# SyncE issues the late modulation loads, the own projections come in six full chunks, and silu and own copies go to ScalarE

### What is the reference?

```python
m = silu(c) @ w_ada + b_ada                  # 6 vectors of 2048: sh1, sc1, gt1, sh2, sc2, gt2 (also for c_ctx)
p = modulate(x, sh1, sc1) @ w_in[l]          # w_in is 2048 x 8192: qd kd vd qh zf zb ih gh, 1024 columns each
qh = silu(qh)
logf = log(lb + (1 - lb) * sigmoid(z)); k = (1 - lb) * sigmoid(-z)      # for zf and for zb
o_da = rms_norm(softmax(q1 k1) v - lam * softmax(q2 k2) v)              # q, k after rope, keys also of the context
o_hg = rms_norm(scan(q, k, logf, ih) + scan of the flipped) * silu(gh)
y = concatenate([o_da, o_hg]) @ w_out
h = layer_norm(ALPHA * h + gt1 * y)
ff = square(relu(modulate(h, sh2, sc2) @ w_ff1)) @ w_ff2
return layer_norm(ALPHA * h + gt2 * ff)
```

### Which lines change?

The issue of the 128 late w_ada loads goes from ScalarE to SyncE, which puts them in its fixed order among the weight loads: load t + 2 after sum t. The turns are spread otherwise: one at nearly every slot, none doubled, and four at own chunks of heads 2 to 7. The own weights of heads 1 to 7 come in six chunks of 1024 columns in place of eight of 768, which cuts some products at a tile's border (20 products of 128 to 384 columns for each of the two parts, in place of 16 of 384), and at most one own chunk follows a stripe, but for two after the fifth. TensorE turns the own products at slot 11 and not 10. ScalarE takes the own products from PSUM, computes silu's factor with two exponentials and a logarithm, and copies the own columns of gates and keys; VectorE's part of this, its copies that only gave a signal, and the wait and clearing ahead of the intra levels are gone. In the 16 slab steps SyncE issues a step's row and slab loads ahead of its weight load, and not behind it. In the diff "..." marks what is left out.

```diff
 XST = 4
 RING_A, RING_B = 3, 5
 
-AFTER_FIRST = (1, 1, 3, 3, 3, 4, 4, 4)
-AFTER = (0, 0, 1, 1, 2, 3, 3, 4)
+
+BLOCKS_OWN = 3 * KT
+OWN_CHUNKS = BLOCKS_OWN // CK
+AFTER_FIRST = (1, 1, 3, 3, 4, 4)
+AFTER = (0, 1, 2, 3, 4, 4)
 
 FIRST = [("own", 0), ("own", 1), ("own", 2), ("own", 3), ("stripe", 0), ("stripe", 2)]
 FIRST += [("own", 4), ("own", 5), ("own", 6), ("own", 7), ("stripe", 1), ("stripe", 3)]
...
         for kind, c in FIRST + stripes[4:] if h == 0 else LAST if h == HEADS - 1 else stripes:
             order.append((kind, h, c))
             if kind == "stripe" and h + 1 < HEADS:
-                order += [("own", h + 1, i) for i in range(SMALL) if after[i] == c]
+                order += [("own", h + 1, i) for i in range(OWN_CHUNKS) if after[i] == c]
     return order
 
 
...
 ADA_TURNS = 128
 
 
-ADA_FIRST = {6: 1, 7: 1, 8: 1, 10: 1, 11: 1}
-ADA_HEAD = {0: 1, 1: 1, 2: 1, 3: 1, 4: 2, 5: 2, 6: 2, 7: 1, 8: 1, 9: 1, 10: 1, 11: 1}
-ADA_LAST = {0: 1, 1: 1, 2: 1, 3: 1, 4: 2, 5: 1, 7: 1, 8: 1}
+ADA_FIRST = (6, 7, 8, 9, 10, 11)
+ADA_HEAD = (0, 1, 3, 4, 5, 6, 7, 8, 9, 10, 11)
+ADA_OWN = (2, 3, 4, 5)
+ADA_LAST = (0, 1, 2, 3, 4, 5, 7, 8)
 ADA_STEPS = {m: 1 + m % 2 for m in range(KT, 2 * KT)}
 
 
 def ada_turns(h, e):
 
-    return (ADA_FIRST if h == 0 else ADA_LAST if h == HEADS - 1 else ADA_HEAD).get(e, 0)
-
-
-assert sum(ada_turns(h, e) for h in range(HEADS) for e in range(EVENTS)) + sum(ADA_STEPS.values()) == ADA_TURNS
+    return (ADA_FIRST if h == 0 else ADA_LAST if h == HEADS - 1 else ADA_HEAD).count(e)
+
+
+def ada_own(h, i):
+
+    return int(h > 1 and i in ADA_OWN)
+
+
+assert sum(ada_turns(h, e) for h in range(HEADS) for e in range(EVENTS)) + sum(ada_own(h, i) for h in range(HEADS) for i in range(OWN_CHUNKS)) + sum(ADA_STEPS.values()) == ADA_TURNS
 
 X_MOD, X_HI, X_LO = 4, (6, 8, 10, 12), (7, 9, 11, 13)
 
...
 
                 sp.wait_ge(S["ada0_lo"], 2 * (t - 3))
                 sp.dma_start(adar[t % 4][:, :, :], wada_early[t]).then_inc(S[f"ada0_loaded{t % 4}"], 16)
-            for n in range(EARLY, A_CHUNKS):
+            for n in range(EARLY, EARLY + IN_PLACE + RAW_A):
                 if n < EARLY + IN_PLACE:
 
                     sp.wait_ge(S["ada0_lo"], HALVES - 6 + 2 * ((n - EARLY) // 2))
-                elif n < EARLY + IN_PLACE + RAW_A:
+                else:
                     sp.wait_ge(S["lo_ready"], n - IN_PLACE - RAW_A + 1)
-                else:
-                    sp.wait_ge(S["lo_ready"], n - RAW_A + 1)
                 load(n)
+
+            turns = iter(range(ADA_TURNS))
+
+            def ada_load(t):
+
+                sp.dma_start(adab[t % 2][:, :], wada_late[t]).then_inc(S[f"ada_loaded{t % 2}"], 16)
+
+            def ada_next():
+
+                t = next(turns)
+                if t + 2 < ADA_TURNS:
+                    sp.wait_ge(S["ada_summed"], t + 1)
+                    ada_load(t + 2)
+
+            sp.wait_ge(S["silrow_full"], 1)
+            for t in range(2):
+                ada_load(t)
+            for n in range(STARTED, A_CHUNKS):
+                for m in splits(n):
+                    if EARLY + IN_PLACE + RAW_A <= m + RAW_A < A_CHUNKS:
+                        sp.wait_ge(S["lo_ready"], m + 1)
+                        load(m + RAW_A)
+                kind, h, c = ORDER[n]
+                if kind == "own":
+                    if ada_own(h, c):
+                        ada_next()
+                    continue
+                for e in slots_of(h, c):
+                    for _ in range(ada_turns(h, e)):
+                        ada_next()
 
             def values_load(i):
 
...
                 if m == 12:
                     slab_load(14)
                     slab_load(15)
-                values_load(m + 2)
                 if m + 2 < KT:
                     rows_load(m + 2)
                 if m + 4 < 14:
                     slab_load(m + 4)
+                values_load(m + 2)
             for m in range(KT):
                 if m + 2 < KT:
                     values_load(KT + m + 2)
+                for _ in range(ADA_STEPS[KT + m]):
+                    ada_next()
                 for i in range(IN_SLABS + IN_LATE):
                     if rawb_after(i) == m + 1:
                         sp.wait_ge(S["y_full"], KT + m + 1)
...
                 chunk_ready(n)
                 if i == 0 and h > 0:
                     pe.wait_ge(S["qb_free"], h)
-                for kk in range(2):
-                    t = 2 * i + kk
+                first, count = (2 * 3 * i, 2 * 3) if h == 0 else (CK * i, CK)
+                for t in range(first // 3, (first + count - 1) // 3 + 1):
                     if h == 0:
                         pe.wait_ge(S["x_ready"], t + 1)
+                    b0, b1 = max(first, 3 * t), min(first + count, 3 * t + 3)
                     for w in range(2):
-                        ins = pe.matmul(qb[:, 0:SW], x2[:, t, A0 // OWN, :, :], w2[slot_of(n)][:, w, kk * SW:(kk + 1) * SW],
-                                        start=t == 0 and w == 0, stop=t == KT - 1 and w == 1)
+                        ins = pe.matmul(qb[:, P * (b0 - 3 * t):P * (b1 - 3 * t)], x2[:, t, A0 // OWN, :, :],
+                                        w2[slot_of(n)][:, w, P * (b0 - first):P * (b1 - first)],
+                                        start=t == 0 and w == 0, stop=t == KT - 1 and w == 1, skip_group_check=True)
                 ins.then_inc(S["chunk_used"], 1)
 
             def turn_own(h):
...
                     scores(h - 1)
                 if e == 5 and h > 0:
                     mixed_maps(h - 1)
-                if e == 10 and h + 1 < HEADS:
+                if e == 11 and h + 1 < HEADS:
                     turn_own(h + 1)
                 if h == HEADS - 1:
                     if e == 6:
...
             def gate_chain(h, d):
                 z, s, lg = chain(h, d)
                 cols = slice(0, WIDTH[d])
-                act.wait_ge(S["clamp_ready"], 2 * h + d + 1)
+                _, free, turn = bank_of(h, ZB if d else ZF)
+                act.wait_ge(free, turn)
                 act.activation(z[:, cols], z[:, cols], ACT.Exp)
                 act.drain()
                 act.activation(s[:, cols], z[:, cols], ACT.Ln, bias=1.0)
                 act.drain()
                 act.activation(s[:, cols], s[:, cols], ACT.Exp, scale=-1.0).then_inc(S["gsig_ready"], 1)
                 act.drain()
-                act.activation(lg[:, cols], s[:, cols], ACT.Ln, scale=lbc[:, 2 + d:3 + d], bias=lbc[:, d:d + 1]).then_inc(S["glf_ready"], 1)
+                act.activation(lg[:, cols], s[:, cols], ACT.Ln, scale=lbv[:, 2 + d, h:h + 1], bias=lbv[:, d, h:h + 1]).then_inc(S["glf_ready"], 1)
+                act.activation(own(lfo[d], h), s[:, A0:A1], ACT.Ln, scale=lbv[:, 2 + d, h:h + 1], bias=lbv[:, d, h:h + 1])
 
             def run_exp(h, d):
                 s, cols = chain(h, d)[1], slice(0, WIDTH[d])
                 act.wait_ge(S["run_ready"], 2 * h + d + 1)
+                act.activation(own(ko[d], h), chain(h, d)[0][:, A0:A1], ACT.Copy)
                 act.activation(s[:, cols], s[:, cols], ACT.Exp).then_inc(S["rexp_ready"], 1)
 
             def own_copy(h):
                 act.wait_ge(S["chunk_used"], small_done(h))
                 act.activation(qs[:, :], qb[:, 0:SW], ACT.Copy).then_inc(S["qs_ready"], 1)
 
-            def own_exp(h):
-                act.wait_ge(S["qc_ready"], h + 1)
-                act.activation(sq[:, :], qc[:, 1, :], ACT.Exp, scale=-1.0).then_inc(S["qexp_ready"], 1)
+            def own_take(h):
+                act.wait_ge(S["q_turned"], h + 1)
+                if h > 0:
+                    act.wait_ge(S["own_done"], h)
+                act.activation(sq[:, :], qb[:, OWN:2 * OWN], ACT.Exp, scale=-1.0)
+                act.activation(own(go, h), qb[:, 2 * OWN:3 * OWN], ACT.Copy)
+                act.activation(qc[:, :, :], qb[:, 0:2 * OWN].rearrange("p (t n) -> p t n", n=OWN), ACT.Copy).then_inc(S["qb_free"], 1)
+                act.drain()
+                act.activation(sq[:, :], sq[:, :], ACT.Ln, bias=1.0)
+                act.drain()
+                act.activation(sq[:, :], sq[:, :], ACT.Exp, scale=-1.0).then_inc(S["qexp_ready"], 1)
 
             def map_take(dst, h, use):
 
...
                 if h > 0:
                     if e == 0:
                         run_exp(h - 1, 1)
-                        own_exp(h)
+                        own_take(h)
                     if e == 3:
                         map_take(hgf, h - 1, t_inter(h - 1))
                     if e == 4:
...
             def take_own(h):
 
                 dve.drain()
-                dve.wait_ge(S["q_turned"], h + 1)
-                dve.tensor_copy(qc[:, :, :], qb[:, 0:3 * OWN].rearrange("p (t n) -> p t n", n=OWN)).then_inc(S["qb_free"], 1)
-                dve.drain()
-                dve.tensor_copy(own(go, h), qc[:, 2, :])
+                dve.wait_ge(S["qb_free"], h + 1)
                 dve.stream_shuffle(qtmp[:, 0, :], qc[:, 0, :], SWAP)
```

(79 more changed lines are left out.)

4 lines of the change are left out of this document (removed).

### What does the profiler show before the change?

One profiled execution on the slowest core, in us unless ns is written; L12 is line 12 of the kernel. 1 busy time (PEld: TensorE's weight loads), 2 busy tenths in 40 slices (PEclk: granted clock), 3 DMA queues, 4 the chain that ended last, 5 costly groups with the idle time before them and its releaser, 6 DMA issues.

```text
span 1478.4 us, 15023 instructions; the slowest of 8 cores (1469.9 to 1478.4 us)
## 1 busy us (share of the span) xinstructions
PE 1197.7 (81%) x5206; PEld 914.7 (62%) x5206; DVE 1055.2 (71%) x1520; ACT 660.8 (45%) x790; POOL 74.6 (5%) x70
## 2 busy tenths in 40 slices
PE   3878988889898888897887889886758898787875
PEld 1223877768686777786766667765545566555553
DVE  3877556666666576756667866756989999787876
ACT  2766332313222232223143434224657787666663
POOL 0322200000000000000001400000010000000000
PEclk8777777777777778779987999996969999998987
DMA  9899345656465546565534437996959999999992
GB/s 281 280 339 328 111 154 166 195 164 203 157 215 167 191 156 200 161 203 164 171 100 137 141 108 228 308 309 230 333 180 336 330 330 329 331 336 338 332 334 93
DMA packets 93771, 338.83 MB, mean 229 GB/s; under 512 B 10736, under 2 KB 11200, under 8 KB 89600
## 3 DMA queue, kind: packets, MB, share of 16 engines
q1 hardware_dynamic: 72144, 262.52, 53.5%
q10 hardware_dynamic: 21152, 73.97, 15.8%
q0 software_dynamic: 400, 1.38, 0.3%
HBM read 337.27 MB, written 0.56 MB: 229 GB/s over the span
## 4 chain that ended last, share of the span: by engine, by line
DVE 31%; DMA 29%; PE 20%; ACT 8%; issue 7%; DVEq 3%; ACTq 1%; POOL 0%; SPq 0%; POOLq 0%
DVE w L1286 14%; PE acc L702 10%; DMA adab<-wada_late 9%; DMA rawb<-wstream 9%; ACT w L977 5%; DMA raw<-wstream 5%; DVE adab L1636 5%; DMA mrow<-rows 4%; PE acc L899 2%; DMA xst<-xc 2%; PE tb L757 1%; DVE g L1484 1%; PE sc L736 1%; DVE w L1368 1%; DVE xkf L1568 1%
## 5 line engine op out<-in xcount | busy, mean ns | idle before, releaser
L702 PE MATMUL acc<-x,w 128*128 128x512 f32 (+1 forms) x1920 | 433.5, 393 | 52.6 <-DVE w L1286 28.5
L702 PEld LDWEIGHTS acc<-x,w 128*128 128x128 f32 x1920 | 363.8, 224 | 112.5 <-issue 50.0
L1286 DVE TENSOR_TENSOR w<-rawb,w 128x1024 fp32r<-128x1024 f32 x266 | 312.4, 1219 | 52.1 <-ACT w L977 51.2
L977 ACT ACTIVATE w<-rawb 128x1024 fp32r<-128x1024 f32 x266 | 268.8, 1051 | 53.1 <-DMA rawb<-wstream 40.6
L1286 DVE TENSOR_TENSOR w<-raw,w 128x1024 fp32r<-128x1024 f32 (+1 forms) x160 | 176.5, 1122 | 141.1 <-ACT w L977 140.7
L977 ACT ACTIVATE w<-raw 128x1024 fp32r<-128x1024 f32 (+1 forms) x160 | 152.6, 974 | 274.9 <-PE acc L702 93.6
L1636 DVE CUSTOM_DVE_ANT_0 adab<-adab,silrow 128x1024 f32<-128x1024 f32 x128 | 156.2, 1221 | 63.8 <-DMA adab<-wada_late 63.2
L944 PE MATMUL sc<-w,uhl 128*128 128x512 f32 x512 | 147.3, 426 | 22.7 <-DVE uhl L1809 9.9
L899 PE MATMUL acc<-w,fhl 128*128 128x512 f32 x512 | 145.4, 430 | 24.6 <-DVE w L1286 23.2
L944 PEld LDWEIGHTS sc<-w,uhl 128*128 128x128 f32 x512 | 94.8, 200 | 74.0 <-issue 31.3
L899 PEld LDWEIGHTS acc<-w,fhl 128*128 128x128 f32 x512 | 99.0, 205 | 64.9 <-ACT w L977 25.3
(11 more groups left out here) (246 smaller groups left out, 1123.8 us busy)
## 6 DMA issues: line engine op xcount, KB each, us to landing
rawb<-wstream SPq DMA_DIRECT2D x266, 512.0 KB, 18.0
adab<-wada_late ACTq DMA_DIRECT2D x128, 512.0 KB, 4.3
raw<-wstream SPq DMA_DIRECT2D x101, 512.0 KB, 4.9
adar<-wada_early SPq DMA_DIRECT2D x32, 1024.0 KB, 9.6
raw<-wsmall SPq DMA_DIRECT2D x59, 384.0 KB, 3.8
xst<-xc ACTq DMA_DIRECT2D x16, 384.0 KB, 9.2
xkf<-xt SPq DMA_DIRECT2D x14, 384.0 KB, 5.0
mrow<-rows SPq DMA_DIRECT2D x16, 256.0 KB, 4.3
```

Of the source, the lines that this page charges most:

```text
L702: ins = pe.matmul(bank[:, lo:hi], w2[slot_of(n)][:, w, kk * P:(kk + 1) * P], x2[:, CK * j + kk, lo // OWN:hi // OWN, x, :], start=j == 0 a ...
L977: act.activation(whi(slot)[:, 0:width(n)], buf[:, 0:width(n)], ACT.Copy).then_inc(S["hi_ready"], 1)
L1286: tt(wlo(slot)[:, 0:w], raw_of(n)[0][:, 0:w], w2[slot].bitcast(f32)[:, 0, 0:w], ALU.subtract).then_inc(S["lo_ready"], 1)
```

### How long did it take before?

| | before |
|---|---|
| time, median of 3 runs (lowest to highest) | 1486.26 us (1483.84 to 1487.38) |
| the profiled execution: its time / its span | 1480.18 us / 1478.4 us |
| spans of the 8 cores | 1469.9 to 1478.4 us |
| granted TensorE clock, cores 0 to 3 / 4 to 7 (medians) | 0.891 / 0.838 |
| busy: PE / PEld / DVE / ACT | 1197.7 / 914.7 / 1055.2 / 660.8 us |
| late modulation sums (L1636) | 128, 156.2 us busy, 63.8 us idle before them, of it 63.2 on the load |
| chain that ended last | DVE 31%, DMA 29%, PE 20%, ACT 8%, issue 7% |

### What was predicted before the run?

The prediction took hand-overs, with no engine full, to bound the head stage. 33 us from TensorE's idle time plus 12 from slab steps minus 9 for added products gave 36 us, so 1450 us, 8 times in 10 between 1424 and 1477.

### What happened to the run time?

The kernel now needs 7.5% less time.

| | before | after |
|---|---|---|
| ratio of the times | 1 | 0.9251 (95% interval 0.9229 to 0.9274) |
| time, median of 4 runs (lowest to highest) | 1485.60 us (1483.84 to 1487.38) | 1389.37 us (1374.32 to 1412.12) |
| the profiled execution: its time / its span | 1480.18 / 1478.4 us | 1374.42 / 1372.6 us |
| spans of the 8 cores | 1469.9 to 1478.4 us | 1350.0 to 1372.6 us |
| granted TensorE clock, cores 0 to 3 / 4 to 7 (medians) | 0.891 / 0.838 | 0.911 / 0.909 |

The ratio leaves out two executions of after (1404.32 and 1412.12 us) in which some cores had a lower granted clock; times 1485.60 us it makes the change worth 111 us.

The account below looks back on a forecast made before the run.

Parts of the forecast that it names:

- half of TensorE's idle time, 33 us, as the gain of the head stage: Heads, 310 to 770 us: TensorE idles about 14 of every 100 us, some 66 us; half comes back, 33 us.
- hand-overs set the pace: Head stage: no engine full, both dies equally long at clocks 0.891 and 0.838, so passing raw load, parts and product bounds it.
- ScalarE's wait for sums and VectorE's wait for late loads: Heads, 310 to 930 us: VectorE waits 34.2 us for late modulation loads, ScalarE 25.0 us for sums; the change removes ScalarE's.
- The early split behind a single own chunk: Heads: own chunks put singly between stripes, so a slot is split behind a long stripe; no gain of its own given.
- The 9 us for eight more products in each head: Own products of 7 heads: 8 more in each, estimated at 0.16 us each net, a cost of 9 us.
- The slab steps, 12 us: Slab steps: rows arrive late by 18.0 us; issued a step earlier, they give back about 12 us.
- The tail keeps its length: After 930 us: bound by DMA, so its length stays the same.
- The other side, 1496 us, by SyncE's waits and by a lower clock for a denser TensorE: SyncE waits for sums ahead of weight loads, late loads queue in value steps, clock falls: 1496 us; chance of slower 0.08.

### Why was the prediction right in its direction and wrong in its size?

The forecast was 1450 us, 36 us faster; the kernel got 111 us faster. The main cause is the six full own chunks in place of eight smaller ones, one between two stripes but for the last pair: alone they take the kernel before to a ratio of 0.9671 (1443.8 against 1495.43 us, some 49 of the 111 us), and with eight chunks at the old places the changed kernel goes from 0.9251 back to 0.9443, some 29 us. After them come the slab steps, 16.9 us shorter, and the single turns of the late modulation: doubled again they make the heads 8 to 12 us longer, which the time of the whole kernel does not show clear of noise (0.9312, interval 0.9255 to 0.9370, against 0.9229 to 0.9274).

Below, the head stretch is the time from the first to the last scores product, which holds nearly all of the second to the last head: 488.5 us before and 401.7 us after on core 0.

**What the own chunks do.** Splits are placed two chunks ahead in the order. With one own chunk between stripes, the next stripe is split before the present stripe's slot work; with two, ScalarE and VectorE do the slot work first, and TensorE waits for the split. (During the first head, the own chunks of the second come in pairs in the changed kernel too.) In the kernel before, behind a pair on core 0 (start, length, engine, operation, [idle before and what ended it]):

```profile
454.84 1.58 PE L719 MATMUL qb<-w,x 128*128 128x384 f32 x8
...
456.71 1.79 ACT L977 ACTIVATE w<-raw 128x1024 fp32r<-128x1024 f32 x2 [2.83 <-PE qb L719]
...
459.45 1.22 DVE L1636 CUSTOM_DVE_ANT_0 adab<-adab,silrow 128x1024 f32<-128x1024 f32 x1
...
460.59 2.09 DVE L1286 TENSOR_TENSOR w<-raw,w 128x1024 fp32r<-128x1024 f32 x2
...
461.96 5.46 PE L702 MATMUL acc<-x,w 128*128 128x512 f32 x12 [5.54 <-DVE w L1286]
```

The own products end at 456.42 us; VectorE has the key's rotation and a late sum in hand and subtracts only from 460.59; TensorE goes on at 461.96. The changed kernel has one pair left, behind the fifth stripe, and there a wait of that kind is left, with ScalarE in a head's gates until 460.41:

```profile
455.33 2.24 PE L760 MATMUL qb<-w,x 128*128 128x128 f32 x14
...
459.06 1.03 ACT L1090 ACTIVATE lf<-g,lbv 128x768 f32<-128x768 f32 x1
...
460.32 1.99 ACT L1019 ACTIVATE w<-raw 128x1024 fp32r<-128x1024 f32 x2
461.39 1.23 DVE L1319 TENSOR_TENSOR w<-raw,w 128x1024 fp32r<-128x1024 f32 x1 [3.98 <-ACT w L1019]
...
462.77 0.76 PE L742 MATMUL acc<-x,w 128*128 128x512 f32 x1 [5.20 <-DVE w L1319]
```

Put in pairs in the changed kernel, the six chunks made the head stretch 17 to 26 us longer, eight in the old places 38 us. The rest between them goes with the number and size of the chunks: in 400 us on core 0 ScalarE waited 146.1 us for raw loads with eight and 113.9 us with six in pairs, against 43.1 us with six placed singly. The long wait of the two excerpts is only a part of this. It came twice a head before (22.9 and 22.9 us in 400 us) and once after (31.0 us), but also only once with six in pairs (30.8 us), with eight in the old places (33.3 us) and with the six chunks alone in the kernel before (48.1 us). So the chunks alone take the second one away, and so does the rest of the change without them, and what pairs cost in the changed kernel lies in the late raw loads and in short waits of TensorE. Why the raw loads come later there was not isolated.

**The step that failed: half of TensorE's idle time, 33 us, as the gain of the head stage.** The prediction took TensorE's idle time in the heads as some 66 us and gave back half. It was taken from a core with a clock of 0.77, where TensorE was busy 85.64 of 100 us. The head stretch fell by 86.8 us on core 0. On that core TensorE idled for 85.2 us of it, not 66, and 52.4 us of that went, not half of 66. The other 34.4 us are TensorE's own busy time for the same products, 403.3 to 368.9 us, at a clock of 0.90 before and 0.96 after: a term that the sum did not have. How much of it is the clock is not shown. What the busy share of a core at a low clock hides is seen on core 4 of before: with 0.79 it was busy 20.9 us longer than core 0 and idle 18.7 us less, for the same length. The prediction had noted that both dies need the same time whatever their clock, and had drawn from it that hand-overs set the pace; it did not then count that such a stretch can shrink by more than the slow core's idle time.

**That ScalarE's wait for sums and VectorE's wait for late loads were what the change removed.** Half right. The waits went, ScalarE's for sums entirely and VectorE's from 29.2 to 4.0 us in 400 us, but they were little of the time. With the issue moved to SyncE alone nothing moved (ratio 0.9974, 0.9943 to 1.0004), and with it moved back nothing was lost in the heads (404.2 against 401.7 us on core 0, 403.3 against 405.8 us on core 1). The doubled turns cost the heads 8 to 12 us while SyncE issues. With issue and turns both as before ScalarE waits 125.2 us for sums in 400 us, and the head stretch is 10 to 21 us longer than after on the four cores at 0.94; against doubled turns alone it is 2 to 4 us longer on two cores at that clock. The Trainium skill (DMA: Bandwidth & Descriptors, section "Issuing engines are not separate DMA queues") says that loads from different engines run on the same DMA engines, and that the issuer saves only its own time to initiate them. In this the trace agrees: with the issue moved alone the median landing of a late load stays 4.3 us.

**The early split behind a single own chunk.** The prediction named it and gave it no term of its own. The excerpts above show it at work in one kind of wait; that it is all of what the placing gave is not shown. The own chunks, placed singly and six in place of eight, were the largest part, some 49 us alone.

**The 9 us for eight more products in each head.** Wrong: in the changed kernel, on core 0 at a clock of 0.96, all 256 own products of eight chunks took 53.8 us and the 312 of six chunks 54.9 us, and the head stretch kept TensorE busy for 372.3 and 368.9 us. The 56 more products cost 1.1 us.

**The slab steps, 12 us.** Right in kind and a little low: this stretch is 16.9 us shorter on core 0 and 15.1 us on core 4, and in the twelve steps that were named the waits for rows fell from 18.0 to 0.2 us (those of the late slabs stayed, 6.8 and 5.8 us). The order of SyncE's loads was not undone by itself, and the clearing ahead of the intra levels went in the same stretch.

**The tail keeps its length.** Right: 595.3 us before and 593.2 us after on core 0; the DMA engines are busy for 0.98 of the stretch from 1000 to 1340 us of after.

**The other side, 1496 us, by SyncE's waits and by a lower clock for a denser TensorE.** Neither came in that size. On SyncE's queue VectorE's waits for late loads fell from 63.2 to 35.3 us over the whole kernel. The clock of the head stretch rose on core 0, from 0.90 to 0.96. But a lower clock does cost now: in the changed kernel with ScalarE's issue a core at 0.84 took 27.4 us longer than one at 0.96.

**What was worth nothing or little.** With silu, the own copies and the signal copies back on VectorE, and the turn back at slot 10, VectorE was busy 16 us longer and the head stretch 1 to 3 us longer on cores at 0.96. TensorE's 15.3 us of waits for the own copy at slot 10 were not lost time by themselves either: with the turn put back to slot 10 the head stretch is 401.6 to 405.6 us, because ScalarE is no longer late there (0.3 us of such waits in 400 us).

**What stays open.** The six chunks alone leave a head stretch of 433.7 us on core 6, and the whole change 403.0 us there. Issue and turns together account for 19 of these 31 us on that core (and for 10 and 11 on cores 4 and 5), slot work by itself for at most 4. The rest, 8 us or more, may be a joint effect of slot work with the others, or of the clock (0.94 against 0.96); no run tells. Why the clock rose was not isolated: the best cores had 0.89 to 0.91 in the head stretch of the kernel before and of the one with SyncE's issue alone, and 0.93 to 0.96 in every other kernel here.

### What carries over to other kernels?

Where splits run a fixed number of chunks ahead through a small ring, the order of large and small chunks decides which slot work stands ahead of the next large chunk's split: put one small chunk between two large ones rather than pairs, and read each long wait for its place in that order. When a core with a lower clock takes no longer than the others, read the idle time on the core with the highest clock; and when the hand-overs go, matmul time can shrink with them. The Trainium skill (Perfetto Trace Analysis, section "Identifying the Most-Contended Engine") calls matmul busy time a poor measure of headroom and the weight loads' busy share a better one. The trace agrees with the first half: on core 0 of the kernel before, matmuls were busy for 403.29 of 488.5 us (83%), which left 85.2 us, but the stretch lost 86.8 us and still had 32.8 us idle. Weight loads were busy for 70% before and 80% after; whether they are the better measure no run here tests.

### What did the runs show of the hardware?

The granted clock comes in pairs of cores: in the changed kernel with the heads' slot work put back, cores 0 and 1 had 0.84 in the head stretch, 2 and 3 had 0.96, 4 and 5 had 0.95, 6 and 7 had 0.85. In the kernel before a lower clock cost nearly nothing in the head stretch (490.7 us at 0.79, 488.5 us at 0.90), and with only the issue moved to SyncE 5 to 12 us (498.4 us at 0.80 and 500.8 us at 0.81, 489.3 to 493.6 us at 0.89 to 0.91); in the changed kernel with the issue back on ScalarE it costs 27 us (431.6 us at 0.84, 404.2 us at 0.96).
